# Gathering two tables of expert rows row by row in turn, with a wait on the third gather ahead

## The chip, the cores and the metric

The kernel runs on one NeuronCore of a Trainium2 chip. The metric is the time of one execution in microseconds (us), as the median of several. Its engines are TensorE (PE in the profile), VectorE (DVE), ScalarE (ACT), GpSimd (POOL) and SyncE (SP). DMAs issued by any of them run on the same 16 DMA engines.

## The reference

Two transformer blocks run one after the other on 256 tokens of width 1024, in float32. The first has convolution, sliding-window attention and a mixture of 32 experts; the second has attention, Hyena filters and a PEER layer. The change touches the PEER layer alone, at the very end:

```python
q = (xc @ wq).reshape(128, 8, 2, 128)            # a chunk of 128 tokens, 8 heads
s1 = einsum('chd,hnd->chn', q[:, :, 0], keys1)   # 128 keys each
s2 = einsum('chd,hnd->chn', q[:, :, 1], keys2)
v1, i1 = top_k(s1, 16); v2, i2 = top_k(s2, 16)
best, pos = top_k(all sums v1 + v2, 16)          # 16 of 16384 experts a head
g = softmax(best)
a = einsum('chkd,cd->chk', u_tab[eidx], xc)      # first table
wgt = gelu(a) * g
out = einsum('chk,chkd->cd', wgt, v_tab[eidx])   # second table
```

Each token picks 8 x 16 = 128 rows of each table. A row is 1024 floats, 4 KB. Two chunks of 128 tokens and 128 picks give 256 picks, and each pick is gathered from two tables: 512 gathers, each of one row for every one of 128 partitions (tokens), 0.524 MB.

## The kernel before, in words

The 256 picks are cut in eight groups of GROUP = 32 (j = 0 to 7, four for each chunk; i is the pick in its group). "u" is the first table, `peer_u_2`, and "v" the second, `peer_v_2`. All gathers are issued by GpSimd from one loop (L1149 to L1166) in the order of TURNS (L40): whole groups, u0, u1, v0, u2, v1, u3, v2 and so on to u7, v6, v7. A group of v thus comes one group of u behind its own.

A gathered row lies in one of 28 buffers (L229 to L232). The first 54 gathers take them in the order of ROW_ORDER (L234), in which a buffer stands when earlier work has left its room; room_reader (L1148) names the last matmul of that work. From then on each gather takes the buffer that was used longest ago, so a buffer comes round after 28 gathers. Before a gather GpSimd waits for up to four things: the row numbers of the group (`rowid_ready`, L1154), the room of a buffer used for the first time (L1156), the reader of the buffer's last row (L1159), and the landing of an earlier gather (L1162), which awaited (L251) gives:

```python
m = n - (6 if n < 64 else 10)
return None if m < 0 else row_place(*TURNS[m // GROUP], m % GROUP)
```

Who reads what:

- VectorE, dots_of (L2117 to L2135; the operation is L2128): one dot product of a u row with the token's vector for each pick, in order; each waits for its row.
- VectorE, weigh (L2137): after a group's dots and ScalarE's gelu, it makes the group's 32 weights. VectorE, picks_of (L2106; best_of and rows_of_table from L2060): top 16 searches and row numbers of a group, which give `rowid_ready`. VectorE's order is dots 1, weigh 1, picks 3, dots 2, weigh 2, picks 4 and so on.
- ScalarE, diagonals (L1442; L1451): for each v row a 128 x 128 diagonal matrix of the weights.
- TensorE, sum_rows (L1003; L1018): two matmuls of 128 x 512 for each v row, diagonal times row, summed up in PSUM.
- VectorE, add_rows (L2148; L2161): near the end it takes some v rows from TensorE, those with on_vector (L256) true, as multiply and add into SBUF. These are the odd picks of group 6 and those of group 7 below pick 28.

After the last group come the residual (L2164) and the final norm (L2177), then the output.

Of the kernel before, what the change touches and what calls it, by code (L numbers as in the profile page):

```python
# [35 lines left out]
PH, PKEYS, PTOP = 8, 128, 16  # L36
PICKS = PH * PTOP
ROWBUFS = 28
GROUP = 32
TURNS = [("u", 0), ("u", 1), ("v", 0), ("u", 2), ("v", 1), ("u", 3), ("v", 2), ("u", 4), ("v", 3), ("u", 5), ("v", 4),  # L40
         ("u", 6), ("v", 5), ("u", 7), ("v", 6), ("v", 7)]
LAST = 7
EPS = 1e-6
SLOPES = [2.0 ** (-8.0 * (h + 1) / HEADS) for h in range(HEADS)]
MASKED = 1.0e30
# [42 lines left out]
def build(nc, A, out):  # L88
    ctx = ExitStack()
    with ctx:  # L90
# [3 lines left out]
        def sem(name):  # L94
            return ctx.enter_context(nc.semaphore(name))
# [131 lines left out]
        rowid = aflat[:, 512:768].bitcast(I32).rearrange("p (t n) -> p t n", t=NT)  # L227
        rowf = aflat[:, 768:1024].rearrange("p (t n) -> p t n", t=NT)
        rowbufs = [dft[:, :, :, :].rearrange("p a t c -> p (a t c)"), idft[:, :, :].rearrange("p a t -> p (a t)")]  # L229
# [8 lines left out]
        diag = arena2[:, :].rearrange("p (i c) -> p i c", c=P)  # L238

        row_of, last_use, uses = [], {}, collections.Counter()  # L240
        for n in range(len(TURNS) * GROUP):
            b = ROW_ORDER[n] if n < len(ROW_ORDER) else min(last_use, key=last_use.get)
            uses[b] += 1
            row_of.append((b, uses[b], last_use.get(b)))
            last_use[b] = n

        def row_place(table, j, i):
            b, use, before_ = row_of[TURNS.index((table, j)) * GROUP + i]
            return b, use

        def awaited(n):  # L251

            m = n - (6 if n < 64 else 10)
            return None if m < 0 else row_place(*TURNS[m // GROUP], m % GROUP)

        def on_vector(j, i):  # L256
            return i % 2 == 1 and (j == LAST - 1 or (j == LAST and i < GROUP - 4))

        picks_on = {eng: list(itertools.accumulate([0] + [int(on_vector(j, i) == (eng == "vector")) for j in range(LAST + 1) for i in range(GROUP)]))
                    for eng in ("vector", "tensor")}  # L260

        def sums_to(j, i):
            return picks_on["tensor"][GROUP * j + i + 1]

        def adds_to(j, i):
            return picks_on["vector"][GROUP * j + i + 1]

        def row_reader(n):
            table, j = TURNS[n // GROUP]
            i = n % GROUP  # L270
            if table == "u":
                return "dotted", GROUP * j + i + 1
            if on_vector(j, i):
                return "added", adds_to(j, i)
            return "summed", sums_to(j, i)
# [17 lines left out]
        def ev(name):  # L293

            if name not in events:
                events[name] = sem(name)
            return events[name]
# [80 lines left out]
        def full(eng, name):  # L378
            b, n = groups[name]
            eng.wait_ge(bank_full[b], n)  # L380
            return psum[:, b, :]
# [10 lines left out]
        def _(pe):  # L392
# [610 lines left out]
            def sum_rows(j):  # L1003

                t = j // 4
                if j % 4 == 0:
                    for n in range(2):
                        bank(f"acc{t}{n}", (4 + 2 * t + n,))
                for i in range(GROUP):
                    if on_vector(j, i):  # L1010
                        continue
                    b, use = row_place("v", j, i)
                    pe.wait_ge(ev(f"row_in{b}"), 16 * use)
                    pe.wait_ge(ev("diag_ready"), sums_to(j, i))
                    first = j % 4 == 0 and i == 0
                    final = j % 4 == 3 and i == GROUP - 1
                    for n in range(2):
                        last = nc.tensor.matmul(psum[:, 4 + 2 * t + n, :], diag[:, i, :], rowbufs[b][:, n * 512:(n + 1) * 512],  # L1018
                                                start=first, stop=final)
                    last.then_inc(ev("summed"), 1)  # L1020

            for j in range(LAST + 1):
                sum_rows(j)
# [111 lines left out]
        @block.gpsimd  # L1135
        def _(pool):
            nc.gpsimd.memset(epscol[:, :], EPS).then_inc(ev("pool_set"), 1)
            nc.gpsimd.memset(ones[:, :], 1.0).then_inc(const_in, 32)
            for row, flat in prm_rows[ACT_ROWS:]:
                pool.dma_start(row, flat).then_inc(prm_in, 16)  # L1140
            nc.gpsimd.memset(mrow, 0.0).then_inc(ev("pool_set"), 1)
            for dst, nm in ((rbias[:, 0:GROUPS], "b_group"), (rbias[:, GROUPS:], "b_expert"), (sinkrow[:, :], "sinks"),
                            (qkg[:, 0, :], "q_norm_g_2"), (qkg[:, 1, :], "k_norm_g_2")):
                pool.dma_start(dst, A[nm].to_broadcast([P, A[nm].shape[1]])).then_inc(ev("bcast_in"), 16)
            pool.dma_start(wroute[:, :, 0:GROUPS], A["w_group"][0].rearrange("(p k) n -> p k n", p=P)).then_inc(ev("bcast_in"), 16)
            pool.dma_start(wroute[:, :, GROUPS:], A["w_expert"][0].rearrange("(p k) n -> p k n", p=P)).then_inc(ev("bcast_in"), 16)

            room_reader = {2: "bo011", 6: "bo111", 10: "bx11", 12: "pq01", 16: "pq11", 20: "pq21", 24: "pq31"}  # L1148
            for turn, (table, j) in enumerate(TURNS):  # L1149
                tab = A["peer_u_2" if table == "u" else "peer_v_2"][0]  # L1150
                for i in range(GROUP):
                    b, use, before_ = row_of[turn * GROUP + i]
                    if table == "u" and (i == 0 or (j == 0 and i == PTOP)):
                        pool.wait_ge(ev("rowid_ready"), j + 2 if j else 1 + (i > 0))  # L1154
                    if use == 1 and b in room_reader:
                        full(pool, room_reader[b])  # L1156
                    if use > 1:
                        reader, count = row_reader(before_)
                        pool.wait_ge(ev(reader), count)  # L1159
                    landed_row = awaited(turn * GROUP + i)  # L1160
                    if landed_row:
                        pool.wait_ge(ev(f"row_in{landed_row[0]}"), 16 * landed_row[1])  # L1162
                    k = GROUP * (j % 4) + i
                    pool.indirect_dma_start(out=rowbufs[b], out_offset=None, in_=tab,  # L1164
                                            in_offset=bass.IndirectOffsetOnAxis(ap=rowid[:, j // 4, k:k + 1], axis=0)).then_inc(
                                                ev(f"row_in{b}"), 16)  # L1166


        @block.scalar
        def _(act):  # L1170
# [261 lines left out]
            def gate_exp(j):  # L1432
                act.wait_ge(ev("best_shift"), j + 1)
                g = gates[:, j // 4, pick_slice(j)]
                a(nc.scalar.activation(g, g, ACT.Exp), "best_exp")
# [52 lines left out]
            gate_exp(1)  # L1488
            for j in range(LAST + 1):
                if j:  # L1490
                    gelu(j)
                if j == 6:
                    final_square(0)
                if 2 <= j + 1 <= LAST:
                    if j:
# [6 lines left out]
        def _(dve):  # L1502
# [61 lines left out]
            for i in range(3):  # L1564
                x, n = fsmall[:, 2 * i + 1, :], fsmall[:, 6, :]
# [81 lines left out]
            def filter_norm(o):  # L1647

                last(V.tensor_scalar(rn, full(dve, f"habs{o}"), EPS, None, ALU.add), f"habs{o}")
                v(V.reciprocal(rn, rn))  # L1650
# [6 lines left out]
            for i in range(4):  # L1657
                emptied(dve, f"ag0{i}")
                m = mergedT[:, 2 * i:2 * i + 2, :].rearrange("p c t -> p (c t)")
# [9 lines left out]
            m, sm, es = stat("p1_m", 16), stat("p1_sm", 16), stat("p1_es", 16)  # L1669
# [28 lines left out]
            for i in range(4):  # L1698
                emptied(dve, f"ag1{i}")
                m = mergedT[:, 2 * i:2 * i + 2, :].rearrange("p c t -> p (c t)")  # L1700
# [243 lines left out]
            for j in range(6):  # L1944
                emptied(dve, f"hy{j // 2}{j % 2}")
                for c in range(2):
                    k = 2 * j + c
# [200 lines left out]
            def add_rows(j):  # L2148

                acc = scratch[:, 0, :]  # L2150
                for i in range(GROUP):
                    if not on_vector(j, i):
                        continue
                    b, use = row_place("v", j, i)
                    k = GROUP * (j % 4) + i
                    w = gates[:, j // 4, k:k + 1]
                    dve.wait_ge(ev(f"row_in{b}"), 16 * use)
                    if j == LAST - 1 and i == 1:
                        V.tensor_scalar(acc, rowbufs[b], w, None, ALU.mult).then_inc(ev("added"), 1)
                    else:  # L2160
                        V.scalar_tensor_tensor(acc, rowbufs[b], w, acc, ALU.mult, ALU.add).then_inc(ev("added"), 1)  # L2161
                    dve.wait_ge(ev("added"), adds_to(j, i))
# [79 lines left out]
```

## Time and profile before

| What | Value |
|---|---|
| median of 3 runs | 1711.26 us (1709.15 to 1712.77) |
| span of the profiled execution, its first to last instruction | 1783.7 us |
| mean granted TensorE clock in it, share of full speed | 0.914 |
| TensorE matmul busy, share of the span | 1504.7 us, 84% |
| VectorE busy | 882.4 us, 49% |
| ScalarE busy | 319.5 us, 18% |
| GpSimd busy | 505.8 us, 28% |
| gathers, packets of the software DMA queue | 268.84 MB, 39.3% of 16 engines |

No time of its own is recorded for the profiled execution beside its span; the span is 72 us longer than the median of the timed runs. A share of the whole span says little here, since the kernel has parts with quite different limits: the gathers fill only the last 770 us of it. GpSimd's busy time is the making of the gathers' descriptors; the flight of a gather is in none of the engines' rows. "Issue" as a releaser is idle time for which the profile shows no cause; "remote" is an event that it can't place.

### The profile page before, as it was taken

What the parts mean: (1) busy time and instruction counts of PE and PEld (TensorE: products, weight loads), DVE (VectorE), ACT (ScalarE), POOL (GpSimd) and SP (SyncE); (2) the same over time, 40 slices, a digit from 0 to 9 for tenths busy, and PEclk for the clock granted to TensorE, in tenths of its full rate; (3) what the DMA queues carried; (4) which work ended last, traced back from release to release, by engine and by line L of the source; (5) the groups of instructions that cost most, each with busy time, mean ns of one, the idle gap of its engine ahead of it and who ended that gap; (6) DMA issues with size and microseconds to landing.
All of it is one profiled execution on the core that took longest, in us unless ns stands there. A gap on an engine that the chain in (4) does not pass through costs nothing.

```text
span 1783.7 us, 18187 instructions
## 1 busy us (share of the span) xinstructions
PE 1504.7 (84%) x6234; PEld 833.2 (47%) x6234; DVE 882.4 (49%) x2004; ACT 319.5 (18%) x647; POOL 505.8 (28%) x540
## 2 busy tenths in 40 slices
PE   8989999999999999999999987576767676767667
PEld 6856554434343434478757776232322222322222
DVE  3986143222232323452153697766665657562744
ACT  3113222111010101301230111321111111120110
POOL 3000000000000000000000254757676767676764
PEclk9999989999999999999999987788788888888889
DMA  9686746999999999942302296999898999999997
GB/s 332 238 296 236 291 149 262 424 429 427 428 429 429 428 428 429 390 143 108 129 1 83 76 379 242 394 354 409 334 396 338 400 342 390 356 379 352 397 355 278
DMA packets 135278, 565.40 MB, mean 317 GB/s; under 512 B 11497, under 2 KB 17430, under 8 KB 122732
## 3 DMA queue, kind: packets, MB, share of 16 engines
q1 hardware_dynamic: 60588, 295.66, 41.4%
q0 software_dynamic: 74416, 268.84, 39.3%
q8 instruction: 33, 0.54, 0.1%
q14 instruction: 33, 0.27, 0.0%
q10 hardware_dynamic: 208, 0.09, 0.0%
HBM read 563.49 MB, written 1.06 MB: 317 GB/s over the span
## 4 chain that ended last, share of the span: by engine, by line
PE 77%; issue 10%; DMA 5%; DVE 4%; POOL 2%; ACT 2%; another core or an unknown queue 0%; ACTq 0%; DVEq 0%; POOLq 0%
PE psum L409 53%; PE psum L1018 21%; DMA ring<-in_peer_v_dram,attnT 2%; POOL ring L1164 2%; DMA ring<-in_peer_u_dram,attnT 1%; DMA dft<-in_peer_v_dram,attnT 1%; PE psum L760 0%; DVE arena L1650 0%; PE psum L766 0%; PE psum L417 0%; DMA tok<-in_peer_u_dram,attnT 0%; DVE spec L1653 0%; DVE ring L1974 0%; DVE scratch L1973 0%; DVE ring L1972 0%
## 5 line engine op out<-in xcount | busy, mean ns | idle before, releaser
L1018 PE MATMUL psum<-ring,arena 128*128 128x512 f32 x772 | 380.4, 643 | 182.3 <-issue 91.1
L409 PE MATMUL psum<-ring,arena 128*64 128x512 f32 (+1 forms) x1552 | 343.8, 594 | 1.4 <-DVE arena L1833 1.4
L1018 PEld LDWEIGHTS psum<-ring,arena 128*128 128x128 f32 x772 | 155.8, 204 | 403.2 <-issue 317.3
L1164 POOL DMA_INDIRECT dft<-in_peer_u_dram,attnT x10 | 9.5, 950 | 1002.7 <-DVE attnT L2098 998.6
L2128 DVE CUSTOM_DVE_ANT_0 scratch<-ring,psum 128x1024 f32<-128x1024 f32 x216 | 254.8, 1218 | 65.3 <-DMA ring<-in_peer_u_dram,attnT 48.7
L409 PE MATMUL psum<-actT,ring 128*128 128x256 f32 (+1 forms) x1424 | 267.7, 349 | 22.1 <-issue 18.6
L409 PEld LDWEIGHTS psum<-actT,ring 128*128 128x128 f32 x1424 | 238.8, 197 | 51.4 <-issue 28.3
L1164 POOL DMA_INDIRECT ring<-in_peer_u_dram,attnT x216 | 205.5, 951 | 159.8 <-issue 64.5
L1164 POOL DMA_INDIRECT ring<-in_peer_v_dram,attnT x218 | 211.2, 969 | 72.5 <-issue 62.5
L409 PEld LDWEIGHTS psum<-ring,arena 128*64 128x64 f32 (+1 forms) x1552 | 110.4, 137 | 219.4 <-issue 206.0
L1451 ACT ACTIVATE arena<-ident,attnT 128x128 f32<-128x128 f32 x226 | 80.5, 395 | 393.1 <-PE psum L1018 149.9
L1875 DVE TENSOR_TENSOR arena<-arena,psum 128x512 f32<-128x512 f32 x16 | 16.9, 1057 | 203.9 <-PE psum L409 203.9
L409 PEld LDWEIGHTS psum<-arena,scratch 128*128 128x128 f32 x544 | 63.4, 192 | 13.0 <-issue 13.0
L409 PE MATMUL psum<-arena,scratch 128*128 128x128 f32 x544 | 67.8, 278 | 0.0
L409 PE MATMUL psum<-tok,arena 128*128 128x512 f32 x128 | 59.2, 605 | 0.0
L409 PE MATMUL psum<-ring,tok 128*128 128x512 f32 x128 | 55.7, 593 | 1.6 <-DVE tok L1702 1.6
L1899 DVE TENSOR_TENSOR resid<-resid,psum 128x512 f32<-128x512 f32 x64 | 44.1, 689 | 13.8 <-PE psum L409 13.8
L2161 DVE SCALAR_TENSOR_TENSOR scratch<-ring,attnT,scratch 128x1024 f32<-128x1024 f32 x24 | 30.8, 1285 | 35.5 <-DMA ring<-in_peer_v_dram,attnT 33.3
L1601 DVE SCALAR_TENSOR_TENSOR arena<-arena,colsB 128x256 f32<-128x256 f32 x120 | 47.7, 480 | 0.0
L1893 DVE COPY tok<-psum 128x512 f32<-128x512 f32 x16 | 11.1, 692 | 72.9 <-PE psum L409 72.9
L2053 DVE MAX8 qT<-arena 128x8 f32<-128x128 f32 x64 | 16.6, 287 | 59.3 <-remote 37.4
L1018 PE MATMUL psum<-dft,arena 128*128 128x512 f32 x40 | 22.1, 667 | 24.0 <-DMA dft<-in_peer_v_dram,attnT 16.9
(390 smaller groups left out, 1434.8 us busy)
## 6 DMA issues: line engine op xcount, KB each, us to landing
ring<-in_w_gate_dram SPq DMA_DIRECT2D x32, 2048.0 KB, 12.3
ring<-in_w_up_dram SPq DMA_DIRECT2D x32, 2048.0 KB, 16.6
ring<-in_w_down_dram SPq DMA_DIRECT2D x32, 2048.0 KB, 13.8
ring<-in_w_in_dram SPq DMA_DIRECT2D x15, 2048.0 KB, 14.9
ring<-in_ada_w_dram SPq DMA_DIRECT2D x12, 2048.0 KB, 10.2
ring<-in_w_out_dram SPq DMA_DIRECT2D x4, 2048.0 KB, 7.8
ring<-in_peer_wq_dram SPq DMA_DIRECT2D x4, 2048.0 KB, 8.1
ring<-in_w_attn_out_dram SPq DMA_DIRECT2D x2, 2048.0 KB, 12.1
```

Of the source, the lines that this page charges most:

```text
L409: return nc.tensor.matmul(o, lhsT, rhs, start=(k == 0), stop=(k == n - 1))
L1018: last = nc.tensor.matmul(psum[:, 4 + 2 * t + n, :], diag[:, i, :], rowbufs[b][:, n * 512:(n + 1) * 512], start=first, stop=final)
L1164: pool.indirect_dma_start(out=rowbufs[b], out_offset=None, in_=tab, in_offset=bass.IndirectOffsetOnAxis(ap=rowid[:, j // 4, k:k + 1], axis ...
L1451: nc.scalar.activation(diag[:, i, :], ident[:, :], ACT.Identity, scale=gates[:, j // 4, k:k + 1]).then_inc(ev("diag_ready"), 1)
L1601: V.scalar_tensor_tensor(yT[:, c, :], vpad[:, c, j:j + T], w, yT[:, c, :], ALU.mult, ALU.add).then_inc(ev("tap"), 1)
L1875: V.tensor_tensor(hperm, silu.rearrange("p (q k) -> p q k", k=4), psum[0:BOTH, 4, :].rearrange("p (q k) -> p q k", k=4), ALU.mult).then_in ...
L1893: V.tensor_copy(yrow[:, 512:1024], psum[0:BOTH, 6, :]).then_inc(ev("y_ready1"), 1)
L1899: V.tensor_tensor(r, r, psum[:, MIX_BANK[n, t], :], ALU.add).then_inc(ev("mixed"), 1)
L2053: step(V.max(vals[:, 8 * r:8 * r + 8], src))
L2128: V.tensor_tensor_reduce(dotjunk[:, i % junk, :], rowbufs[b], x, 1.0, 0.0, ALU.mult, ALU.add, dots[:, t, k:k + 1]).then_inc(ev("dotted"), 1)
L2161: V.scalar_tensor_tensor(acc, rowbufs[b], w, acc, ALU.mult, ALU.add).then_inc(ev("added"), 1)
```

## The change

The order of the gathers is written out row by row. It begins with 40 rows of u, then a u row and a v row in turn until u ends, then the rest of v. The v row in turn is 40 picks behind the u row beside it. A gather now waits for the landing of the third before it, from the first gather to the last. The choice of a buffer is the same rule applied to the new order. The rows that VectorE sums are now the odd ones of the last 8 of group 6, and those of group 7 as before, and the pick that starts VectorE's sum is moved along.

```diff
+SKEW = 8
+def gather_order():
+    firsts = [("u", j, i) for j in range(LAST + 1) for i in range(GROUP)]
+    seconds = [("v", j, i) for j in range(LAST + 1) for i in range(GROUP)]
+    ahead = GROUP + SKEW
+    order = firsts[:ahead]
+    for n, second in enumerate(seconds):
+        order += firsts[ahead + n:ahead + n + 1] + [second]
+    return order
+
+GATHERS = gather_order()
...
         def awaited(n):
-            m = n - (6 if n < 64 else 10)
-            return None if m < 0 else row_place(*TURNS[m // GROUP], m % GROUP)
+            m = n - 3
+            return None if m < 0 else row_place(*GATHERS[m])
 
         def on_vector(j, i):
-            return i % 2 == 1 and (j == LAST - 1 or (j == LAST and i < GROUP - 4))
+            return i % 2 == 1 and ((j == LAST - 1 and i >= GROUP - SKEW) or (j == LAST and i < GROUP - 4))
...
-            for turn, (table, j) in enumerate(TURNS):
+            for n, (table, j, i) in enumerate(GATHERS):
...
-                    if j == LAST - 1 and i == 1:
+                    if j == LAST - 1 and i == GROUP - SKEW + 1:
                         V.tensor_scalar(acc, rowbufs[b], w, None, ALU.mult).then_inc(ev("added"), 1)
```

The body of GpSimd's loop, its waits and their order, is the same; it is one loop level less deep.

## Rows read from the trace of the kernel before

**Rows 1.** stretches, gathers alone: stretch, us, GpSimd busy (instructions), TensorE clock, DMA share, GB/s.

```profile
1013.00:1111.30 98.30, 47.87 (x50) 0.83 0.82 310
1111.30:1767.10 655.80, 443.99 (x462) 0.82 0.96 370
1767.10:1783.80 16.70, 0.00 (x0) 0.85 0.28 109
```

**Rows 2.** the same view, 20 us in which the gathers are undisturbed.

```profile
1227.00:1247.00 20.00, 15.13 (x17) 0.86 1.03 409
```

**Rows 3.** timeline of GpSimd: start, us, operation, idle before it and its releaser.

```profile
1085.83 0.94 POOL L1164 DMA_INDIRECT ring<-in_peer_u_dram,attnT  x1 [10.17 <-PE psum L409]
1087.08 0.94 POOL L1164 DMA_INDIRECT ring<-in_peer_u_dram,attnT  x1 [0.30 <-issue]
...
1111.32 0.94 POOL L1164 DMA_INDIRECT ring<-in_peer_u_dram,attnT  x1 [10.82 <-PE psum L409]
```

**Rows 4.** timeline of all engines in a congested place.

```profile
1438.83 1.01 PE L1018 MATMUL psum<-ring,arena 128*128 128x512 f32 x1 [2.22 <-issue]
...
1441.63 1.01 PE L1018 MATMUL psum<-ring,arena 128*128 128x512 f32 x1 [1.79 <-issue]
...
1443.03 0.29 DVE L2053 MAX8 qT<-arena 128x8 f32<-128x128 f32 x1 [2.50 <-remote]
...
1449.40 0.76 DVE L2068 TENSOR_TENSOR spec<-qT 128x256 f32<-128x256 f32 x2 [3.91 <-issue]
...
1450.27 0.94 POOL L1164 DMA_INDIRECT ring<-in_peer_u_dram,attnT  x1 [6.95 <-remote]
```

**Rows 5.** chain of waits, 1388 to 1403 us: start, us, what.

```profile
1388.75 5.96 DMA ring<-in_peer_u_dram,attnT
1394.71 0.03 issue
...
1394.98 0.94 POOL ring L1164
...
1402.47 6.38 DMA dft<-in_peer_v_dram,attnT
```

**Rows 6.** timeline of GpSimd, 14th to 20th gather (four of the seven).

```profile
1032.32 0.94 POOL L1164 DMA_INDIRECT ring<-in_peer_u_dram,attnT  x1 [1.11 <-DMA ring<-in_peer_u_dram,attnT]
1034.36 1.10 POOL L1164 DMA_INDIRECT tok<-in_peer_u_dram,attnT  x1 [1.10 <-DMA ring<-in_peer_u_dram,attnT]
...
1042.48 0.94 POOL L1164 DMA_INDIRECT ring<-in_peer_u_dram,attnT  x1 [1.11 <-DMA ring<-in_peer_u_dram,attnT]
1044.53 0.94 POOL L1164 DMA_INDIRECT ring<-in_peer_u_dram,attnT  x1 [1.10 <-DMA ring<-in_peer_u_dram,attnT]
```

**Rows 7.** timelines of GpSimd and VectorE: three gathers after a pause, and their dots.

```profile
1631.88 0.95 POOL L1164 DMA_INDIRECT ring<-in_peer_u_dram,attnT  x1 [5.36 <-remote]
1633.32 0.94 POOL L1164 DMA_INDIRECT ring<-in_peer_u_dram,attnT  x1 [0.50 <-remote]
1635.43 0.94 POOL L1164 DMA_INDIRECT ring<-in_peer_u_dram,attnT  x1 [1.17 <-remote]
...
1636.23 1.22 DVE L2128 CUSTOM_DVE_ANT_0 scratch<-ring,psum 128x1024 f32<-128x1024 f32 x1 [1.39 <-DMA ring<-in_peer_u_dram,attnT]
...
1638.47 1.22 DVE L2128 CUSTOM_DVE_ANT_0 scratch<-ring,psum 128x1024 f32<-128x1024 f32 x1 [1.00 <-DMA ring<-in_peer_u_dram,attnT]
...
1641.01 1.22 DVE L2128 CUSTOM_DVE_ANT_0 scratch<-ring,psum 128x1024 f32<-128x1024 f32 x1 [1.31 <-DMA ring<-in_peer_u_dram,attnT]
```

**Rows 8.** one line's instructions: duration ns min/median/max, first and last start, forms.

```profile
L1018 PE MATMUL psum<-ring,arena x772: 589/592/1222, 1135.6 to 1774.4; 128*128 128x512 f32 x193
```

**Rows 9.** timeline of VectorE, from one group's dots to the next.

```profile
1498.34 1.22 DVE L2128 CUSTOM_DVE_ANT_0 scratch<-ring,psum 128x1024 f32<-128x1024 f32 x1
...
1499.62 1.22 DVE L2128 CUSTOM_DVE_ANT_0 scratch<-ring,psum 128x1024 f32<-128x1024 f32 x1
...
1551.84 1.22 DVE L2128 CUSTOM_DVE_ANT_0 scratch<-ring,psum 128x1024 f32<-128x1024 f32 x1
```

More of the change, by code:

```diff
@@ L39 @@
 GROUP = 32
-TURNS = [("u", 0), ("u", 1), ("v", 0), ("u", 2), ("v", 1), ("u", 3), ("v", 2), ("u", 4), ("v", 3), ("u", 5), ("v", 4),
-         ("u", 6), ("v", 5), ("u", 7), ("v", 6), ("v", 7)]
 LAST = 7
+SKEW = 8
[8 more added lines that the diff above has]
+GATHERS = gather_order()
 EPS = 1e-6
@@ L240, in build @@
         row_of, last_use, uses = [], {}, collections.Counter()
-        for n in range(len(TURNS) * GROUP):
+        for n in range(len(GATHERS)):
             b = ROW_ORDER[n] if n < len(ROW_ORDER) else min(last_use, key=last_use.get)
@@ L245, in build @@
             last_use[b] = n
+        place_of = {gather: n for n, gather in enumerate(GATHERS)}
         def row_place(table, j, i):
-            b, use, before_ = row_of[TURNS.index((table, j)) * GROUP + i]
+            b, use, before_ = row_of[place_of[table, j, i]]
             return b, use
         def awaited(n):
-            m = n - (6 if n < 64 else 10)
-            return None if m < 0 else row_place(*TURNS[m // GROUP], m % GROUP)
+            m = n - 3
+            return None if m < 0 else row_place(*GATHERS[m])
         def on_vector(j, i):
-            return i % 2 == 1 and (j == LAST - 1 or (j == LAST and i < GROUP - 4))
+            return i % 2 == 1 and ((j == LAST - 1 and i >= GROUP - SKEW) or (j == LAST and i < GROUP - 4))
         picks_on = {eng: list(itertools.accumulate([0] + [int(on_vector(j, i) == (eng == "vector")) for j in range(LAST + 1) for i in range(GROUP)]))
@@ L268, in row_reader @@
         def row_reader(n):
-            table, j = TURNS[n // GROUP]
-            i = n % GROUP
+            table, j, i = GATHERS[n]
             if table == "u":
@@ L1148, in _ @@
             room_reader = {2: "bo011", 6: "bo111", 10: "bx11", 12: "pq01", 16: "pq11", 20: "pq21", 24: "pq31"}
-            for turn, (table, j) in enumerate(TURNS):
+            for n, (table, j, i) in enumerate(GATHERS):
                 tab = A["peer_u_2" if table == "u" else "peer_v_2"][0]
[L1151 to L1166, printed above, removed]
+                b, use, before_ = row_of[n]
+                if table == "u" and (i == 0 or (j == 0 and i == PTOP)):
+                    pool.wait_ge(ev("rowid_ready"), j + 2 if j else 1 + (i > 0))
+                if use == 1 and b in room_reader:
+                    full(pool, room_reader[b])
+                if use > 1:
+                    reader, count = row_reader(before_)
+                    pool.wait_ge(ev(reader), count)
+                landed_row = awaited(n)
+                if landed_row:
+                    pool.wait_ge(ev(f"row_in{landed_row[0]}"), 16 * landed_row[1])
+                k = GROUP * (j % 4) + i
+                pool.indirect_dma_start(out=rowbufs[b], out_offset=None, in_=tab,
+                                        in_offset=bass.IndirectOffsetOnAxis(ap=rowid[:, j // 4, k:k + 1], axis=0)).then_inc(
+                                            ev(f"row_in{b}"), 16)
         @block.scalar
```

## The prediction

> **What bounds the kernel now.** I read the table of stretches first. The first gather starts at 1013 us, the last at 1766, and 16.7 us of work follow. From 1111.3 us on, 462 gathers take 655.8 us, or 1.42 us each, with the 16 DMA engines at a share of 0.96 and 370 GB/s [rows 1]. Where nothing disturbs the gathers the DMA moves 409 GB/s, and 17 gathers start in 20 us [rows 2]. A gather is 128 rows of 4 KB, 0.524 MB, so 409 GB/s is 1.28 us each. GpSimd itself needs 0.94 us of work and 0.30 of pause, 1.25 us in all [rows 3]. So GpSimd and DMA are nearly level, and the lower bound of the late stretch is 462 x 1.28 = 591 us, 65 below what it takes.
>
> Those 65 us are lost in one place of each pair of turns. The timelines there show GpSimd paused 6.95 us, TensorE idle 1.8 to 2.2 us before each single 1.01 us matmul, and VectorE waiting 2.5 to 3.9 us before steps of 0.3 and 0.76 us [rows 4]. Most releasers are "issue" or "remote", that is, nothing the profile shows. The profiled span is 1783.7 us, the median of the timed runs 1711.26, 72 less. I suspect, and no row proves, that most of this congestion belongs to the profiled execution. If so the timed kernel already runs near 1.28 us a gather.
>
> Before 1111.3 us the gathers wait for TensorE to release the slots of the last query weights: 10.17 us before the 39th gather and 10.82 us before the 51st [rows 3].
>
> **The change, part by part.**
>
> *The wait on the third gather ahead.* This replaces a wait on the sixth (first 64) or the tenth. In the late stretch the wait on the tenth is idle: when a gather flies for 5.96 to 6.38 us in saturated queues [rows 5], only five are in the air at 1.25 us each. A wait on the third puts a loop in the path of every gather: three issue periods cannot be shorter than one flight plus the time from landing to the next issue. That such a loop governs is visible where the wait on the sixth binds now: the 14th to 20th gathers start some 2.05 us apart, most released by DMA, and the six periods from 1032.32 to 1044.53 are 12.2 us, the whole loop while weights share the DMA [rows 6].
>
> The price needs the loop in an otherwise quiet queue. After a pause of 5.36 us a gather starts at 1631.88 and the dot product that needs its row starts at 1636.23: 4.35 us. The next two start at 1633.32 and 1635.43, and their dots at 1638.47 and 1641.01: 5.15 and 5.58 us, with VectorE waiting on the landing each time [rows 7]. Those were issued 1.44 and 2.11 us after the one ahead, about the spacing the rule would force. From landing to issue the chain of waits has a gather at 1394.98 after a landing at 1394.71: 0.27 us [rows 5]; it is not the same wait, only the nearest row. The period lies between (4.35 + 0.27)/3 = 1.54 and (5.58 + 0.27)/3 = 1.95 us, and the mean flight of 5.03 gives 1.77. Even the low end is above the 1.42 of now.
>
> A rule speaks against this. The Trainium skill, DMA: Bandwidth & Descriptors, section on the anatomy of one DMA on the SWDGE path, fits a DMA issued by GpSimd as 2.0 us plus its bytes over 436 GB/s. For 0.524 MB that is an estimate of 3.2 us, and the loop would be (3.2 + 0.27)/3 = 1.16 us, below GpSimd's own 1.25, so the wait would cost nothing. The trace disagrees: its quietest gather took 4.35 us to its reader.
>
> *The alternating order.* It adds and removes no gather. A group of 32 first-table rows now takes 64 places instead of 32, so VectorE's dots (1.22 us each) [rows 7] get one row per two places and are paced by arrival. TensorE needs two matmuls of 0.59 us [rows 8] per second-table row, 1.2 us, and gets one per two places. At 1.77 us a place a pair of groups takes 113 us. VectorE now needs 92: 32 dots at 1.28 (1498.34 to 1499.62), 41 us, and 51 us from the end of a group's last dot (1500.84) to the first of the next (1551.84) [rows 9]. Both engines fit, so I cost the order at nothing; if the cover of 113 us were gone and pairs took 82, that block would be next.
>
> *Waits and what is behind them.* A buffer comes round after 28 places, 50 us at 1.77. A row that lands 5 us after its issue has 45 us until its buffer is wanted, 6 less than the block, so GpSimd may stand up to 6 us in each of some six blocks; that is 36 us at most, nothing if the block is shorter without the congestion. I take nothing and leave the 36 to the range. The first second-table row of a group stands 19 places behind the last first-table row, 34 us, and the weighing is done by then. Only GpSimd's queue is behind the new wait; it holds nothing but gathers. SP and ACT issue no more and no fewer.
>
> *The early part.* With three in the air the first 50 gathers run slower, but they wait for TensorE anyway: the 39th to 50th need 12 x 1.77 = 21 us from 1085.8 and the 51st may not start before 1111.3 [rows 3]. Cost nothing; without that cover it would be 12 x 0.5 = 6 us.
>
> *The tail.* Fewer sums move to VectorE (only the last 8 of group 6, and those of 7). They are spread through arrivals 1.77 us apart, TensorE needs 1.2, so nothing piles up. The last gather flies 5 instead of 6 us: 1 us gained, left out.
>
> **Sum.** On the profiled execution 462 x (1.77 - 1.42) = +162 us, span about 1945. For the timed kernel I take both sides shorter: 1.28 now, and 1.60 after, near the low end, since the congestion that lengthens flights may also be less there: 462 x 0.32 = +148. 1711 + 148 = 1859, rounded to 1860.
>
> **The rivals.**
>
> *A, forecast (0.68): the loop of three binds.* Bounds: 1.54 against 1.42 gives +55 (1766), and (1.95 - 1.42) x 462 = +245 (1956).
>
> *B (0.20), not slower: the loop does not bind.* For it: flights in the trace are measured through a reader and in a profiled execution. It decides at a loop below 3 x 1.28 = 3.84 us, so a flight below 3.6. Then the stretch falls to the DMA's 1.28: 1711 - 65 = 1646 if the congestion is real in timed runs and alternation ends it, about 1700 if it is the profiler's. Against it: no row has a flight that short. By the fit of the Trainium skill, DMA: Bandwidth & Descriptors, this rival would be what happens.
>
> *C (0.05): the loop is harmless but VectorE's chain of 92 us a pair stays the limit.* 64 places in 92 us is 1.44 us, as now: 1711, within 0.2%.
>
> *D (0.07), slower by another way: buffers.* The loop is short, but alternation leaves a first-table row unread through the 51 us block. 28 places at 1.28 are 36 us, less 5 of flight 31: GpSimd stands 20 us in each of some six blocks, +120, less 65: about 1766. It needs the block to last 51 us in timed runs too.
>
> That the change does not do what it says: a wait on the third might be met already. With 5 gathers in the air now [rows 5] it cannot be.
>
> **How the numbers follow.** Slower: A and D, 0.75. Faster: most of B, 0.18. Same: C and the rest of B, 0.07; 0.2% is about what a measurement of this kernel can tell. The range of 8 in 10 leaves out the fast half of B below 1690 and the top of A above 1930. A's own range is 1766 to 1930.
>
> **What would show it.** Right: after 1111 us gathers start in a steady beat of 1.6 to 1.9 us, idle released by DMA landings rather than "issue"; GB/s from 370 to near 300; the congested places gone; TensorE and VectorE waiting for rows evenly. Wrong: starts still 1.25 apart, or GpSimd released by VectorE or TensorE. A beat below 1.42 us would fell the forecast.

## The result and the profile after

The changed kernel takes 2044.68 us (median of 4, 2043.92 to 2051.93) against 1710.47 for the kernel before. The ratio is 1.196, 95% interval 1.193 to 1.198: 334 us slower. The forecast was right in sign and mechanism, and far too small: +149 us, 1860, with a range that ended at 1930.

The profiled execution spans 2043.5 us, as long as a timed run. For the kernel before that was not so (1783.7 against some 1711), so it was profiled a second time among the experiments (e9 below). That execution spans 1709.3 us. **The comparison in this part is made against that second profile**; the first is in the rows ahead of the prediction.

Stretches of the changed kernel, gathers alone (stretch, us, GpSimd busy with its instructions, TensorE clock, DMA share, GB/s); they answer to [rows 1] and [rows 2]:

```profile
1013.00:1111.30 98.30, 45.21 (x48) 0.90 0.86 291
1111.30:2027.60 916.30, 444.48 (x465) 0.90 0.82 268
2027.60:2043.50 15.90, 0.84 (x1) 0.81 0.27 91
1250.00:1650.00 400.00, 191.84 (x205) 0.90 0.82 268
```

The same of the second profile of the kernel before:

```profile
1013.00:1111.30 98.30, 64.00 (x67) 0.90 0.99 382
1111.30:1689.20 577.90, 425.08 (x446) 0.85 1.02 407
1689.20:1709.30 20.10, 0.00 (x0) 0.84 0.29 115
1250.00:1650.00 400.00, 291.00 (x307) 0.83 1.02 406
```

In the 400 us from 1250 the kernel before starts 307 gathers, one in 1.30 us, the changed one 205, one in 1.95 us. The bytes of a gather are the same, so GB/s falls from 406 to 268. Note the DMA share: 0.82, though the DMA moves 268 GB/s of 409. The share counts the time that packets take, and that time is not fixed. In this stretch a packet of 4 KB takes 0.200 us on average in the changed kernel, and 0.164 in the kernel before. Where one gather is alone (e7 below), its first sixteen packets take 0.51 us each in the median and the later ones 0.16. So packets that find the DMA empty take longer, and the share counts that as busy time.

Where the 334 us lie, from the starts of the 51st and the last gather in the two traces:

| | before, second profile | changed |
|---|---|---|
| first gather starts | 1013.0 | 1012.9 |
| 51st gather starts | 1090.8 | 1116.2 |
| last gather starts | 1688.2 | 2026.6 |
| span | 1709.3 | 2043.5 |

The first 50 gathers cost 25 us more, the 461 periods after them 910.4 against 597.4 us, 313 more (1.975 against 1.296 us each), and what follows the last gather 4 us less.

Two words are used from here on. A gather's *flight* runs from the start of GpSimd's instruction (so it holds GpSimd's own 0.94 us) to the landing; the *gap* runs from a landing to the start of the gather that waited for it.

GpSimd in the changed kernel (timeline: start, us, operation, idle before it and its releaser), which answers to [rows 3, 6]:

```profile
1665.03 0.94 POOL L1177 DMA_INDIRECT ring<-in_peer_u_dram,attnT  x1 [1.02 <-DMA ring<-in_peer_v_dram,attnT]
1666.31 0.94 POOL L1177 DMA_INDIRECT ring<-in_peer_v_dram,attnT  x1 [0.34 <-issue]
1668.98 0.94 POOL L1177 DMA_INDIRECT ring<-in_peer_u_dram,attnT  x1 [1.74 <-DMA ring<-in_peer_v_dram,attnT]
1671.03 0.94 POOL L1177 DMA_INDIRECT ring<-in_peer_v_dram,attnT  x1 [1.11 <-DMA ring<-in_peer_u_dram,attnT]
1672.30 0.94 POOL L1177 DMA_INDIRECT ring<-in_peer_u_dram,attnT  x1 [0.33 <-issue]
```

The beat is uneven: two gathers start 1.3 us apart, then the next two starts follow 2.7 and 2.05 us behind. Three starts take 6.00 us here (1665.03 to 1671.03), one flight and one gap. The chain that ended last runs along that loop (start, us, what):

```profile
1659.07 5.21 DMA ring<-in_peer_v_dram,attnT
1664.27 0.02 issue
1664.30 0.02 POOLq L1175
1664.31 0.72 issue
1665.03 5.23 DMA ring<-in_peer_u_dram,attnT
```

A gather starts at 1659.07 and lands 5.21 us later. An instruction of 0.02 us on L1175, the wait on the landing, is passed, 0.72 us go by, and the third gather after it starts. From the landing of the 55th gather on there are 455 such gaps, and 413 of them are 0.76 us within 0.01, worked out from the landing records. Between 1116 and 2027 us the chain lies in flights for 72% of the time and in "issue", most of it the gap, for 14%; TensorE's matmuls have 5%, at places where the chain leaves the loop for some us. The flights, from the answer on the line of the gathers, and four rows of the table of waits after 1111 us (us in total, times, longest):

```profile
DMA to landing us min/median/max: 4.1/5.2/8.9
...
DVE scratch L2141 <- DMA ring<-in_peer_u_dram,attnT: 420.2, 160, 3.9
PE psum L1032 <- DMA ring<-in_peer_v_dram,attnT: 327.7, 177, 5.2
POOL ring L1177 <- DMA ring<-in_peer_v_dram,attnT: 146.4, 113, 2.6
...
POOL ring L1177 <- PE psum L1032: 57.7, 67, 1.9
```

VectorE and TensorE now wait for rows everywhere, 160 and 177 times, where [rows 4] had "issue" and "remote". The last row looks like the prediction's sign of being wrong, GpSimd released by TensorE. It is not: of the 75 gathers from the 55th on that the profile puts down to TensorE, 72 start 0.76 us after the landing of the third gather ahead (within 0.02), so the landing let them go.

### The profile page after: what moved, and what is told of

The parts are those of the page before. It is cut to its first block, busy times and chain, and to the rows that moved or that the text cites. A ratio compares the mean times of both kernels' runs of the same rounds, so it can differ in the third digit from the quotient of the medians.

```text
span 2043.5 us, 18283 instructions
## 1 busy us (share of the span) xinstructions
PE 1598.1 (78%) x6282; PEld 828.0 (41%) x6282; DVE 867.0 (42%) x1992; ACT 313.6 (15%) x659; POOL 504.7 (25%) x540
## 4 chain that ended last, share of the span: by engine, by line
PE 47%; DMA 36%; issue 7%; DVE 6%; POOL 1%; ACT 1%; POOLq 0%; DVEq 0%; SPq 0%; ACTq 0%
PE psum L423 43%; DMA ring<-in_peer_v_dram,attnT 16%; DMA ring<-in_peer_u_dram,attnT 14%; PE psum L1032 2%; DMA tok<-in_peer_u_dram,attnT 2%; DMA tok<-in_peer_v_dram,attnT 2%; DMA dft<-in_peer_u_dram,attnT 1%; DMA idft<-in_peer_v_dram,attnT 1%; POOL ring L1177 1%; DMA ring<-in_w_in_dram 1%; DVE qT L2068 0%; DVE scratch L2141 0%; DVE kdup L2068 0%; DVE qT L2066 0%; PE psum L774 0%
## 5 line engine op out<-in xcount | busy, mean ns | idle before, releaser
L1032 PE MATMUL psum<-ring,arena 128*128 128x512 f32 x812 | 464.5, 704 | 339.8 <-DMA ring<-in_peer_v_dram,attnT 327.7
L2141 DVE CUSTOM_DVE_ANT_0 scratch<-ring,psum 128x1024 f32<-128x1024 f32 x216 | 260.8, 1220 | 422.7 <-DMA ring<-in_peer_u_dram,attnT 421.9
L1177 POOL DMA_INDIRECT dft<-in_peer_u_dram,attnT x18 | 17.0, 942 | 1018.1 <-DVE attnT L2111 998.0
L423 PE MATMUL psum<-actT,ring 128*128 128x256 f32 (+1 forms) x1424 | 261.8, 347 | 7.5 <-issue 3.9
L423 PEld LDWEIGHTS psum<-actT,ring 128*128 128x128 f32 x1424 | 234.6, 194 | 34.9 <-issue 11.5
L1464 ACT ACTIVATE arena<-ident,attnT 128x128 f32<-128x128 f32 x238 | 74.8, 389 | 147.6 <-PE psum L1032 142.8
L1032 PE MATMUL psum<-tok,arena 128*128 128x512 f32 x68 | 42.7, 759 | 25.6 <-DMA tok<-in_peer_v_dram,attnT 25.5
L1032 PE MATMUL psum<-idft,arena 128*128 128x512 f32 x64 | 39.3, 747 | 25.6 <-DMA idft<-in_peer_v_dram,attnT 25.5
L423 PE MATMUL psum<-tok,arena 128*128 128x512 f32 x128 | 59.2, 605 | 0.0
```

Of the source, the lines that this page charges most:

```text
L423: return nc.tensor.matmul(o, lhsT, rhs, start=(k == 0), stop=(k == n - 1))
L1464: nc.scalar.activation(diag[:, i, :], ident[:, :], ACT.Identity, scale=gates[:, j // 4, k:k + 1]).then_inc(ev("diag_ready"), 1)
L2141: V.tensor_tensor_reduce(dotjunk[:, i % junk, :], rowbufs[b], x, 1.0, 0.0, ALU.mult, ALU.add, dots[:, t, k:k + 1]).then_inc(ev("dotted"), 1)
```

## The experiments

All are edits of the changed kernel unless said otherwise, and all ratios are to the kernel before, run beside them.

**e1, the order alone.**

```diff
-            m = n - 3
+            m = n - (6 if n < 64 else 10)
```

> The changed kernel with the wait of the kernel before (the sixth gather ahead for the first 64, then the tenth); the row-by-row order stays. Theory 1, the loop over the third gather is the whole loss: this runs as the kernel before, 1690 to 1725 us, late gathers 1.28 to 1.42 us apart. Rival 2, the alternating order costs by itself (buffers freed late, readers starved): most of the 334 us stays, over 1900 us. Rival 3, the order gains and the wait hid it: under 1690 us.

Measured: 1712.29 us against 1712.11, ratio 1.0002 (0.999 to 1.0013). The order costs nothing and gains nothing. Its profile:

```profile
1250.00:1650.00 400.00, 289.80 (x308) 1.00 1.02 407
...
DMA to landing us min/median/max: 4.3/11.6/13.0
```

The late gathers start 1.30 us apart, as before, at 407 GB/s. Flights are 11.6 us: gathers queue, and the queue keeps the DMA full.

**e2, the wait alone**, an edit of the kernel before.

```diff
-            m = n - (6 if n < 64 else 10)
+            m = n - 3
```

> The kernel before, in its order of whole groups, with the wait on the third gather ahead. Theory 1: the loop binds in any order, 2045 us within 25, starts 1.97 us apart after 1111 us. Rival 2, the order is to blame: near 1710 us.

Measured: 2048.91 us, ratio 1.199 (1.196 to 1.201). With whole groups in turn the same wait costs the same:

```profile
1250.00:1650.00 400.00, 193.50 (x205) 0.73 0.82 269
...
DMA to landing us min/median/max: 4.1/5.2/9.1
```

205 gathers in 400 us and a median flight of 5.2, both equal to the changed kernel. e1 and e2 together give the whole loss to the wait, and none to the order. e1 also ends the prediction's rival D, in which the new order makes buffers hold the gathers up: it has that order and loses nothing.

**e3, e5, e6: one more in the air at a time.**

```diff
-            m = n - 3
+            m = n - 4
```

(5 in e5, 6 in e6.)

> The changed kernel with the wait on the fourth gather ahead. Theory 1: period = (flight + 0.76) / 4. With the flight at 5.1 us as with three in the air 1.47 us, 1711 + 462 x (1.47 - 1.28) = 1799 us; with the flight grown to 5.6 us 1.59 us, 1854 us. Rival 2, order: about 2045 us. Rival 4, a fixed pace of the DMA for this pattern whatever the number in the air: about 2045 us too, with flights of 7 us.

> The changed kernel with the wait on the fifth gather ahead. Theory 1, period = (flight + 0.76) / number in the air, with a flight that has grown from 5.2 us with three to 5.8 with four and should be about 6.4 with five: 1.43 us, 1711 + 462 x (1.43 - 1.29) = 1776 us. If the flight stays at 5.8: 1.31 us, about 1720 us. Rival: a cost in every wait that is paid whatever the number, as 1877 us with four is: over 1850 us.

> The changed kernel with the wait on the sixth gather ahead throughout. Theory 1: the loop is longer than six times the DMA's 1.28 us only if a flight is over 6.9 us; so the DMA binds, 1712 us within 10, starts 1.29 us apart. Rival, flight grows with each further gather in the air by 0.6 us and keeps the loop just above: (7.0 + 0.76) / 6 = 1.29, the same; above 1740 us would speak against both.

Measured: 1877.43 us (ratio 1.098, 1.095 to 1.101), 1747.43 (1.020, 1.017 to 1.024) and 1719.19 (1.0042, 1.003 to 1.0053). The three in turn, gathers of 400 us and flights; e3:

```profile
1250.00:1650.00 400.00, 231.06 (x245) 0.95 0.91 320
...
DMA to landing us min/median/max: 4.2/5.8/10.4
```

e5:

```profile
1250.00:1650.00 400.00, 277.75 (x295) 0.99 1.00 387
...
DMA to landing us min/median/max: 4.3/5.9/10.5
```

e6:

```profile
1250.00:1650.00 400.00, 286.78 (x306) 1.00 1.01 399
...
DMA to landing us min/median/max: 4.2/6.9/12.1
```

Both of my figures for e3 (1799 with an unchanged flight, 1854 with one of 5.6) were low, since the flight is 5.8. For e5 the flight was expected to grow to 6.4 and give 1776 us, or to stay at 5.8 and give 1720. It stayed, at 5.9, and the time is 27 us above the figure for that. e6 was expected at 1712 and is 7 us above. In each of the three (median flight + 0.76) over the number in the air gives the period within 0.03 us, until that falls to the DMA's 1.28.

**e7, one in the air.**

```diff
-            m = n - 3
+            m = n - 1
```

> The changed kernel with the wait on the gather just ahead: one in the air. It measures the flight with nothing ahead of it. Theory 1: 4.35 us, the quiet flight of the kernel before, and 0.76: 5.1 us a gather, 1013 + 512 x 5.1 + 18 = 3642 us. Rival a, the flight of 5.2 us does not depend on what is ahead: 5.96 us each, 4083 us. Rival b, the fixed 2.0 us plus bytes over 436 GB/s of the Trainium skill (DMA: Bandwidth & Descriptors, anatomy of the SWDGE path), an estimate of 3.2 us: 3.96 us each, 3058 us.

Measured: 3610.08 us, one run.

```profile
1250.00:1650.00 400.00, 74.57 (x80) 0.59 0.36 106
...
DMA to landing us min/median/max: 4.0/4.2/7.5
```

80 gathers in 400 us are 5.0 us each; flight 4.2 and gap 0.76 make 4.96. This is the quiet flight by itself: the 4.35 us of [rows 7] was right but for the reader's start. The fixed part and the rate in the Trainium skill (DMA: Bandwidth & Descriptors, anatomy of the SWDGE path) give an estimate of 3.2 us for the same gather. The measured 4.2 us decides: for this row-by-row indirect gather the Trainium skill's figure is a full microsecond short. The trace's parts of a gather alone show where the time goes (medians, from the start of GpSimd's instruction): the instruction ends at 0.94 us, the first packet starts at 1.64, the last one ends at 3.91, and the landing is at 4.23. So GpSimd's own 0.94 us is about as long as what that figure lacks; that it is the same microsecond is not shown.

**e8, half the rows.**

```diff
-                pool.indirect_dma_start(out=rowbufs[b], out_offset=None, in_=tab,
-                                        in_offset=bass.IndirectOffsetOnAxis(ap=rowid[:, j // 4, k:k + 1], axis=0)).then_inc(
+                pool.indirect_dma_start(out=rowbufs[b][0:64, :], out_offset=None, in_=tab,
+                                        in_offset=bass.IndirectOffsetOnAxis(ap=rowid[0:64, j // 4, k:k + 1], axis=0)).then_inc(
```

> The changed kernel, wait on the third ahead, each gather fetching the rows of 64 of the 128 partitions (the rows of tokens 64 to 127 of a chunk are left out and old contents are used in their place). Theory 1, a flight is mostly fixed time: its transfer falls from 1.28 to 0.64 us, the flight to 4.0 to 4.6 us, the period to 1.6 to 1.8 us, 1860 to 1960 us. Rival, the flight is transfer and queueing: 2.6 us or so, period at GpSimd's 1.25, under 1700 us.

Measured: 1850.34 us, one run.

```profile
1250.00:1650.00 400.00, 231.86 (x257) 0.98 0.62 169
...
DMA to landing us min/median/max: 3.6/3.8/8.4
```

Half the bytes in the same loop of three: the flight falls from 5.2 to 3.8 us and the period to 400/257 = 1.56 us, not to half. The flight, the period and the time are all just below what Theory 1 gave (4.0 to 4.6, 1.6 to 1.8, 1860 to 1960). So 1.4 us of the flight went with 0.64 us of transfer, while 3.8 us stay with a DMA that is idle much of the time (share 0.62). If the other half of the rows were worth as much again, 2.4 us would be left that do not depend on the rows; that was not tried. Pure transfer and queueing, the rival, is out.

**e4, the two waits swapped.**

```diff
-                if use > 1:
-                    reader, count = row_reader(before_)
-                    pool.wait_ge(ev(reader), count)
                 landed_row = awaited(n)
                 if landed_row:
                     pool.wait_ge(ev(f"row_in{landed_row[0]}"), 16 * landed_row[1])
+                if use > 1:
+                    reader, count = row_reader(before_)
+                    pool.wait_ge(ev(reader), count)
```

> The changed kernel with the wait on the landing put ahead of the wait on the buffer's reader. Theory 1a: of the 0.76 us from landing to the next issue, 0.50 is that the landing is waited for by an instruction of its own, and the gather itself carries only the wait named first; with the landing named first the gap falls to 0.26, the period by 0.50 / 3 = 0.17 us, the time by 462 x 0.17 = 77 us to about 1968 us. Rival 1b: the 0.76 us is the way of a landing to GpSimd, whoever waits: 2045 us, gap still 0.76.

Measured: 1992.73 us, ratio 1.164 (1.161 to 1.166). The gap from a landing to the third gather after it is 0.26 us (within 0.01) in 408 of the 455 cases, where it was 0.76. The instructions in the two traces show why: in the changed kernel the gather instruction carries the wait on the reader and the landing's wait is an instruction ahead of it; in e4 it is the other way round. So half a microsecond of the loop is the order of two waits in the program. The time falls by 52 us, not 77:

```profile
1250.00:1650.00 400.00, 203.78 (x217) 0.93 0.85 284
...
DMA to landing us min/median/max: 4.2/5.3/8.7
```

The starts moved together and the median flight grew by 0.1 us; (5.3 + 0.26) / 3 = 1.85, and 400/217 = 1.84.

**e10, the waits swapped and five in the air.** The two edits of e4 and e5 together.

> The changed kernel with the wait on the fifth gather ahead and the landing's wait named ahead of the reader's. Theory 1: the loop is a flight of 5.9 us and 0.26, 6.16 / 5 = 1.23 us, below the DMA's 1.28, so the wait costs next to nothing: flights grow until the DMA binds, 1712 to 1725 us against 1747 with the waits as they were. Rival: the 0.5 us saved is lost again to longer flights, as two fifths of it were with three in the air: 1735 to 1747 us.

Measured: 1727.49 us, ratio 1.010 (1.008 to 1.012): 20 us below e5, between the two expectations. The loop of (6.1 + 0.26) / 5 = 1.27 us is level with the DMA's 1.28, and a loop that is only level still costs 1%. Flights vary from 4.5 to 10.5 us, which is a likely reason but was not tested:

```profile
1250.00:1650.00 400.00, 287.35 (x305) 1.00 1.02 400
...
DMA to landing us min/median/max: 4.5/6.1/10.5
```

**e9, the kernel before, profiled again.** No edit.

> The kernel before, unchanged, profiled a second time. Theory P: the congested places and the 72 us by which its first profile exceeds the timed runs belong to profiling this order of work, since the row-by-row order with the same waits is profiled at 1708.9 us: span again 1770 to 1790 us, with late starts 1.42 us apart. Rival: a chance of that one execution: span 1700 to 1715 us, starts 1.29 us apart.

Measured: 1711.15 us and a span of 1709.3. My theory fell: the 72 us are not what profiling does to this order of work, they are one execution. The congested places of [rows 4] are in the first profile and not in the second. What caused them is open; no run repeated them. The second profile is from another chip than e1 to e8, which have none of it either.

| in the air | edit | time, us | median flight | loop: (flight + gap) / number | 400 us / gathers |
|---|---|---|---|---|---|
| 1 | e7 | 3610 | 4.2 | 4.96 | 5.00 |
| 3 | changed | 2045 | 5.2 | 1.99 | 1.95 |
| 3 | e2, other order | 2049 | 5.2 | 1.99 | 1.95 |
| 3 | e4, gap 0.26 | 1993 | 5.3 | 1.85 | 1.84 |
| 3 | e8, half the rows | 1850 | 3.8 | 1.52 | 1.56 |
| 4 | e3 | 1877 | 5.8 | 1.64 | 1.63 |
| 5 | e5 | 1747 | 5.9 | 1.33 | 1.36 |
| 5 | e10, gap 0.26 | 1727 | 6.1 | 1.27 | 1.31 |
| 6 | e6 | 1719 | 6.9 | 1.28 | 1.31 |
| 10 | e1 | 1712 | 11.6 | 1.24 | 1.30 |

No version beats the kernel before. In e1 and in it the DMA runs at 406 to 407 GB/s through the late stretch, 1.3 us a gather against the 1.28 of the undisturbed 20 us of [rows 2], so if 409 GB/s is the DMA's limit for these gathers, which no run tests, nothing that only reorders or releases them has more than 1.5% of that stretch left to win.

## Why the prediction was wrong

**What bounds the kernel: right, and decisive.** GpSimd and the DMA level at 1.25 and 1.28 us, a floor of 591 us for 462 gathers. The second profile has 597.4 for 461 periods. The suspicion that timed runs have no congestion was right in effect; its reason, profiling, was not (e9). One reading in the part on the wait was wrong: "In the late stretch the wait on the tenth is idle", with five gathers in the air. In the second profile the median flight is 11.0 us, so eight or nine are in the air at 1.30 us each, and in 121 of 448 cases a gather starts just 0.76 us after the tenth ahead has landed. The wait binds there and costs nothing, since the DMA is full.

**The loop of three: right as mechanism.** Flight plus gap over three, released by DMA, 268 GB/s; e1 and e2 leave no part of the loss to the order. The prediction rightly let the trace overrule the fit of the Trainium skill (DMA: Bandwidth & Descriptors), and e7 shows the size of the difference, 4.2 against 3.2 us.

**The gap from landing to issue: mis-sized.** I took 0.27 us from a row of the chain and said that it was another wait. It is 0.76 (chain above). The 0.27 was no gap at all, as the timeline of GpSimd in the kernel before shows:

```profile
1380.51 0.94 POOL L1164 DMA_INDIRECT ring<-in_peer_u_dram,attnT  x1 [0.30 <-issue]
...
1393.74 0.94 POOL L1164 DMA_INDIRECT ring<-in_peer_u_dram,attnT  x1 [0.30 <-issue]
1394.98 0.94 POOL L1164 DMA_INDIRECT ring<-in_peer_u_dram,attnT  x1 [0.30 <-DMA ring<-in_peer_u_dram,attnT]
```

The gather at 1394.98 had to wait for the tenth before it, the one at 1380.51, and its wait on that landing was passed by 1389.95. The landing at 1394.71 is that of the fifth before it (1388.75), for which a gather still to come waits. The gather at 1394.98 starts 0.30 us after the one before it has ended, like any gather that waits for nothing. So the 0.26 of e4, with the waits swapped, does not confirm it. [Rows 6] held the true gap: releases by DMA with 12.2 us for six periods, but without the flight it could not be split off. This term was worth 0.49 / 3 = 0.16 us a gather, 75 us.

**The flight: right.** Mean of three readings 5.03 us, measured median 5.2; 0.06 us a gather. That the mean of a reading with nothing ahead (4.35) and two with a gather close ahead came so near is in part luck.

**The step that failed: "For the timed kernel I take both sides shorter: 1.28 now, and 1.60 after, near the low end".** The first half held (1.296). The second had no row: my own terms gave 1.77 after, and I lowered that to 1.60 on the thought that flights in undisturbed executions would be shorter too. They were not; the quiet gather I had read was already undisturbed. Of the 461 x (1.975 - 1.60) = 173 us by which the late stretch was missed, this choice is 461 x 0.17 = 78 us, and the gap and the flight are the other 95. With the terms as read, 1.77 against 1.28, the sum would have been +226, 1937 us; with the right gap +301. Only the side before was shorter in timed runs. Taking 0.14 off it and 0.17 off the side after left the difference near that of the profiled execution (0.32 against 0.35), where it should have grown. The whole miss is 2045 - 1859 = 186 us: these 173, less 7 for a period before of 1.296 and not 1.28, 25 of the early part, less 4 of the tail.

**The early part: "cost nothing" failed, 25 us.** The cover I named, TensorE's release of the query slots at 1085.8 and 1111.3 [rows 3], belonged to the disturbed execution. In the second profile the 39th and 51st gathers wait for nothing, and the 51st starts at 1090.8; the changed kernel's starts at 1116.2.

```profile
1074.35 0.94 POOL L1164 DMA_INDIRECT ring<-in_peer_u_dram,attnT  x1 [0.30 <-issue]
...
1090.81 0.94 POOL L1164 DMA_INDIRECT ring<-in_peer_u_dram,attnT  x1 [0.30 <-issue]
```

The price without the cover, which I gave as 6 us, counted only the last 12 of the 50 gathers.

**Order, VectorE's block, buffers, tail: right.** e1 costs 0.0%. The 51 us block of [rows 9] was part of the same disturbed execution: in the second profile VectorE's work between two groups of dots takes 15.8 us, and then it waits 26 us for a row.

```profile
1365.55 1.22 DVE L2128 CUSTOM_DVE_ANT_0 scratch<-tok,psum 128x1024 f32<-128x1024 f32 x1
...
1382.38 0.19 DVE L2115 TENSOR_TENSOR attnT<-kdup 128x32 f32<-128x32 f32 x1
1408.62 1.22 DVE L2128 CUSTOM_DVE_ANT_0 scratch<-ring,psum 128x1024 f32<-128x1024 f32 x1 [26.05 <-DMA ring<-in_peer_u_dram,attnT]
```

So the 92 us a pair of groups, on which rivals C and D rest, are 57 (41 and 16) without the disturbance, and by these rows neither could happen in a timed run. The tail gained 4 us where I left out 1, since the last flight before was 9.9 us and not 6.

**The range** ended at 1930 because it cut off the top of my own case A, 1956, and that case was priced from a 1.42 us period in the before although I argued for 1.28. Priced from 1.28 its top was 1711 + 462 x (1.95 - 1.28) = 2021, still 24 us short, about what the early part cost.

## What to carry to other kernels

A wait on the n-th transfer ahead is free only while n times the pace of the bound (here 1.28 us of DMA) exceeds one flight plus the gap to the next issue, with room for flights that vary. The flight to take is the one with that many in the air: by the quiet flight, (4.2 + 0.76) / 4 = 1.24, four would have been enough, and four cost 10%. Here three in the air cost 20%, four 10%, five 2%, six 0.4%, ten nothing. Before a wait is moved onto such a loop, look whether it rides on the issuing instruction or stands ahead of it as one of its own, for here that is half a microsecond each time round. And when the span of a profiled execution is 4% longer than the timed runs, profile again before pricing anything from it.

## What was not expected of the hardware

- A flight is not a constant. With one 0.52 MB gather in the air it takes 4.2 us, with three 5.2, with four 5.8, though the DMA moves only 268 to 320 GB/s of 409 then. Part of the growth is queueing. A gather alone keeps the DMA at its packets for 2.3 us (from 1.64 to 3.91 us after its start, e7) and not for 1.28, so one that starts 1.3 us behind meets it there. In the changed kernel some gather packet is in service 99% of the time from 1250 to 1650 us (45% in e7), and no two landings are closer than 1.20 us. Gathers that start under 1.5 us behind the one ahead fly 5.3 us in the median, those over 2.5 us behind 4.9. Why even those take more than 4.2 is open. e8 shows that bytes matter more than their own transfer (1.4 us for 0.64).
- The DMA share overstates use when few transfers are in the air: 0.36 at 106 GB/s (e7), 0.82 at 268, 0.91 at 320 (e3), 1.00 at 387 (e5). Scaled from 409 GB/s at a share of 1.03, 106 GB/s would be 0.27.
- The order of two waits in the program changes the wake-up of GpSimd's gather from 0.76 to 0.26 us.
